# Layer 0's gelu on GpSimd, low-rank products ahead of a row spread, and output banks finished one by one

**Trace summary.** How to read it: one execution, slowest core, us unless ns; L and a number is a source line. 1 busy time by engine, 2 the same in 40 slices (tenths; PEclk the granted TensorE clock), 3 DMA queues, 4 the chain that set the end, 5 groups by cost and what they waited for, 6 DMA issues and landing times.

```text
span 2633.8 us, 43087 instructions
## 1 busy us (share of the span) xinstructions
PE 2548.5 (97%) x16165; PEld 2151.7 (82%) x16165; DVE 1931.5 (73%) x2697; ACT 1492.9 (57%) x2153; POOL 0.2 (0%) x4
## 2 busy tenths in 40 slices
PE   8789999989999999999999999999999999989998
PEld 7575998857888888888888888957999999866998
DVE  7765555767898989898998988677656655766555
ACT  5512334355788888888887886283443443355432
POOL 0000000000000000000000000000000000000000
PEclk9899999998999999999999999999999999999999
DMA  6626552585999999999999996202554552321541
GB/s 254 255 115 273 191 189 102 192 365 198 354 357 349 366 351 362 352 362 354 358 351 351 358 355 239 93 21 100 213 190 169 193 182 83 120 105 72 209 178 60
DMA packets 179291, 615.12 MB, mean 234 GB/s; under 512 B 13664, under 2 KB 71264, under 8 KB 157792
## 3 DMA queue, kind: packets, MB, share of 16 engines
q1 hardware_dynamic: 178592, 609.18, 62.9%
q10 hardware_dynamic: 576, 4.19, 0.5%
HBM read 612.28 MB, written 1.05 MB: 233 GB/s over the span
## 4 chain that ended last, share of the span: by engine, by line
PE 84%; DVE 9%; ACT 4%; DMA 2%; issue 1%; DVEq 0%; SPq 0%; ACTq 0%
PE psum L1934 8%; PE psum L1936 8%; PE psum L1935 8%; PE psum L387 6%; PE psum L389 6%; PE psum L388 6%; PE psum L1967 4%; PE psum L1965 4%; PE psum L1966 4%; PE psum L402 3%; PE psum L403 3%; PE psum L404 3%; DMA ring<-stream_dram 2%; PE psum L2368 1%; PE psum L745 1%; PE psum L1440 1%
## 5 line engine op out<-in xcount | busy, mean ns | idle before, releaser
L2156 DVE TENSOR_TENSOR r_high<-ring,r_high 128x1024 fp32r<-128x1024 f32 x672 | 795.3, 1220 | 60.1 <-ACT r_high L2059 44.1
L2059 ACT ACTIVATE r_high<-ring 128x1024 fp32r<-128x1024 f32 x672 | 704.6, 1062 | 69.0 <-PE psum L1936 50.6
L387 PE MATMUL psum<-r_low,r_high 128*128 128x256 f32 x1408 | 399.8, 284 | 1.3 <-DVE r_high L473 0.9
L389 PE MATMUL psum<-r_low,r_high 128*128 128x256 f32 x1408 | 398.4, 283 | 0.0
L1934 PE MATMUL psum<-r_high 128*128 128x512 f32 x896 | 358.5, 400 | 0.1
L1936 PE MATMUL psum<-r_high 128*128 128x512 f32 x896 | 349.7, 390 | 0.0
L1935 PE MATMUL psum<-r_high 128*128 128x512 f32 x896 | 349.2, 390 | 0.0
L473 DVE TENSOR_TENSOR r_high<-ring,r_high 128x1024 fp32r<-128x1024 f32 x264 | 307.0, 1217 | 9.3 <-ACT r_high L435 9.1
L388 PE MATMUL psum<-r_high 128*128 128x256 f32 x1056 | 298.8, 283 | 0.0
L447 ACT ACTIVATE arena<-psum 128x256 f32<-128x256 f32 x88 | 33.8, 384 | 440.8 <-PE psum L389 437.9
L387 PEld LDWEIGHTS psum<-r_low,r_high 128*128 128x128 f32 x1408 | 269.9, 192 | 6.4 <-DVE r_high L551 1.2
(11 more groups left out here) (577 smaller groups left out, 4539.5 us busy)
## 6 DMA issues: line engine op xcount, KB each, us to landing
ring<-stream_dram SPq DMA_DIRECT2D x160, 1536.0 KB, 6.6
ring<-stream_dram SPq DMA_DIRECT2D x224, 768.0 KB, 7.3
ring<-stream_dram SPq DMA_DIRECT2D x224, 512.0 KB, 6.1
ring<-stream_dram SPq DMA_DIRECT2D x224, 256.0 KB, 4.1
arena<-bias_dram ACTq DMA_DIRECT2D x2, 1024.0 KB, 8.2
pack<-pack_dram SPq DMA_DIRECT2D x1, 1664.0 KB, 16.8
const<-const_dram SPq DMA_DIRECT2D x1, 1060.0 KB, 13.3
x<-x_dram SPq DMA_DIRECT2D x1, 1024.0 KB, 4.8
```

Of the source, the lines that this page charges most:

```text
L387: pe.matmul(dst, hi, f["x_hi"][:, k, :], start=(k == 0), stop=False)
L389: ins = pe.matmul(dst, lo, f["x_hi"][:, k, :], start=False, stop=(k == KD - 1))
L2059: act.activation(dst, src, ACT.Copy).then_inc(sem("moe_w_hi"), 1)
L2156: ins = dve.tensor_tensor(lo, src, hi.bitcast(f32), SUB)
```

**Old kernel.**

| what | before |
|---|---|
| time, median of 3 runs | 2633.46 us |
| profiled execution, its own time | 2635.62 us |
| its span | 2633.8 us |
| PE / DVE / ACT / POOL busy | 2548.5 / 1931.5 / 1492.9 / 0.2 us |
| granted TensorE clock, whole span | 0.989 |
| granted clock, 40 to 80 us / 80 to 120 us | 1.00 / 0.76 |
| PE busy in 80 to 120 us | 25.87 of 40 us |

**Reference program.**

```python
def even_mixer(xn, w_in, ...):                      # layer 0
    proj = xn @ w_in                                # 1024 -> 2816
    lru_x, lru_g, rw = jnp.split(proj, [LRU_WIDTH, 2 * LRU_WIDTH], axis=-1)
    h = rg_lru(causal_dwconv(lru_x, conv_w, conv_b), ...)
    y_lru = jax.nn.gelu(lru_g) * h
    y_rwkv = rwkv7_mixer(rw, shift_mu, w0, w2, a0, a2, g2, k_k, k_a, r_k, gn_w, gn_b)
    return jnp.concatenate([y_lru, y_rwkv], axis=-1) @ w_out

def rwkv7_mixer(p, ...):
    ps = pf + (token_shift(pf) - pf) * mu
    r, k, v, xw, xa, xg = jnp.split(ps, idx, axis=-1)
    decay = jnp.exp(-jnp.exp(-jax.nn.softplus(-(w0 + jnp.tanh(xw) @ w2)) - 0.5))
    a = jax.nn.sigmoid(a0 + xa @ a2)                # low-rank products
    g = jax.nn.sigmoid(xg) @ g2
    kk = hs(k * k_k)
    kk = kk / jnp.maximum(jnp.linalg.norm(kk, axis=-1, keepdims=True), 1e-12)   # the norm
    k = k * (1.0 + (a - 1.0) * k_a)
    o = rwkv7_scan(rh, hs(decay), kh, vh, kk, hs(a))
    ...
```

**Patch.**

- The gelu of layer 0's gate and its product with the recurrence's output move from VectorE to GpSimd, into a buffer in `xc`; its sigmoid on ScalarE moves from before `rwkv_in_act` to behind it. The load of `xc` (the context) starts after that work instead of at the end of the input projection.
- TensorE runs projection slots 6 and 7 in a row and then the key sums; ScalarE evicts slot 6 ahead of the squared keys.
- The low-rank products (`w2a2`) go ahead of the spread of the key norms.
- Three projection pieces move ahead of the convolution on VectorE.
- In the split output projections four row blocks, not six, go by k over all banks; the last four are done bank by bank, each bank signals, and VectorE waits for each.

```diff
-        BY_BANK = 6
+        BY_BANK = 4
...
                     if j + 1 == NT and hf:
                         ins.then_inc(w_used[(f["n0"] + 2) % RING], 1)
-                    elif j + 1 == NT or hf:
+                    else:
                         ins.then_inc(sem("out_tile"), 1)
...
-                    if hf == 0 and (halves or j + 1 < NT):
+                    if each and 2 * j + hf < 2 * NT - 1 or hf == 0 and (halves or j + 1 < NT):
                         out_tile_dve(dve)
...
-            e_steps_dve(dve, 16, 21)
+            e_steps_dve(dve, 16, 24)
...
-            S(dve.tensor_tensor(u1, g, g, MUL))
-            S(dve.tensor_scalar(u1, u1, 0.044715, 1.0, MUL, ADD))
-            S(dve.tensor_tensor(u1, u1, g, MUL), "lru_dve")
...
-            dve.wait_ge(sem("lru_act"), 5)
-            S(dve.tensor_tensor(u2, u2, g, MUL))
-            S(dve.tensor_tensor(yT[:, 0:4, :], yT[:, 0:4, :], u2, MUL))
+        gelu = xc[:, 0:1024].rearrange("p (c t) -> p c t", c=4)
+
+        def lru_gelu_pool(pool):
+            def S(ins, name="pool_step"):
+                step(pool, ins, name)
+            g, y = pj[:, 4:8, 4:260], yT[:, 0:4, :]
+            pool.wait_ge(sem("e_proj_ev"), N_EIN)
+            S(pool.tensor_tensor(gelu, g, g, MUL))
+            S(pool.tensor_scalar(gelu, gelu, 0.044715, 1.0, MUL, ADD))
+            S(pool.tensor_tensor(gelu, gelu, g, MUL), "lru_pool")
+            pool.wait_ge(sem("lru_dve"), 5)
+            S(pool.tensor_tensor(y, y, g, MUL), "lru_pool")
+            pool.wait_ge(sem("lru_act"), 5)
+            S(pool.tensor_tensor(y, y, gelu, MUL), "lru_pool")
...
-            act.wait_ge(sem("lru_dve"), 5)
-            act.activation(u2, u1, ACT.Sigmoid, scale=2.0 * math.sqrt(2.0 / math.pi)).then_inc(sem("lru_act"), 1)
+            act.wait_ge(sem("lru_pool"), 1)
+            act.activation(gelu, gelu, ACT.Sigmoid, scale=2.0 * math.sqrt(2.0 / math.pi)).then_inc(sem("lru_act"), 1)
...
         def rwkv_in_pe(pe):
             ada_pe(pe, 0, ADA_0[0], ADA_0[1])
-            pe.wait_ge(sem("rw_dve"), RW_NORMED)
-            spread_rows_pe(pe, nrm[:, 0, :], 4, "head_sum")
             pe.wait_ge(sem("rw_act"), RW_LOW)
...
             ins.then_inc(sem("rw_gates"), 1)
+            pe.wait_ge(sem("rw_dve"), RW_NORMED)
+            spread_rows_pe(pe, nrm[:, 0, :], 4, "head_sum")
             pe.wait_ge(sem("rw_dve"), RW_KK)
...
                 act.wait_ge(sem("rw_tm"), j + 1)
+                act.wait_ge(sem("lru_pool"), 2)
...
+            pe.wait_ge(sem("lru_pool"), 3)
             part(0, 0)
...
-            e_proj_pe(pe, N_LRU, N_EIN - 1)
+            e_proj_pe(pe, N_LRU, N_EIN)
             rwkv_norm_pe(pe)
-            e_proj_pe(pe, N_EIN - 1, N_EIN)
             rwkv_in_pe(pe)
...
+            e_proj_act(act, 6, 7)
             rwkv_keys_act(act)
-            e_proj_act(act, 6, 7)
+            e_proj_act(act, 7, N_EIN)
             rwkv_norm_act(act)
-            e_proj_act(act, 7, N_EIN)
+            rwkv_in_act(act)
+            lru_gelu_act(act)
+            rwkv_act(act)
+            act.wait_ge(sem("lru_pool"), 3)
             act.dma_start(xc[:, :], ctx_in).then_inc(sem("ctx_in"), 16)
-            lru_gelu_act(act)
-            rwkv_in_act(act)
-            rwkv_act(act)
```

More of the change, by code:

```diff
@@ L694, in add_tile_dve, with out_x_dve @@
             step(dve, dve.tensor_tensor(dst[:, j, :], dst[:, j, :], src, ADD), "dve_step")
-        def out_x_dve(dve, n0, scale_row=None, tmp=None, bank=0, halves=True):
+        def out_x_dve(dve, n0, scale_row=None, tmp=None, bank=0, halves=True, each=False):
             for j in range(NT):
                 for hf in range(2):
-                    if hf == 0 and (halves or j + 1 < NT):
+                    if each and 2 * j + hf < 2 * NT - 1 or hf == 0 and (halves or j + 1 < NT):
                         out_tile_dve(dve)
@@ L979, in lru_dve @@
                                                u1[:, c, :], MUL, ADD), "lru_dve" if (n, c) == (3, 3) else "dve_step")
-            e_steps_dve(dve, 21, 37)
+            e_steps_dve(dve, 24, 37)
             dve.wait_ge(sem("lru_act"), 2)
@@ L995, in lru_dve @@
             for c in range(4):
-                S(dve.tensor_tensor_scan(yT[:, c, :], u4[:, c, :], u5[:, c, :], 0.0, MUL, ADD))
+                S(dve.tensor_tensor_scan(yT[:, c, :], u4[:, c, :], u5[:, c, :], 0.0, MUL, ADD),
+                  "lru_dve" if c == 3 else "dve_step")
             e_steps_dve(dve, 45, 56)
[L999 to L1003, removed]
-            S(dve.tensor_tensor(u1, g, g, MUL))
-            S(dve.tensor_scalar(u1, u1, 0.044715, 1.0, MUL, ADD))
-            S(dve.tensor_tensor(u1, u1, g, MUL), "lru_dve")
[L1008 to L1011, removed]
-            dve.wait_ge(sem("lru_act"), 5)
-            S(dve.tensor_tensor(u2, u2, g, MUL))
-            S(dve.tensor_tensor(yT[:, 0:4, :], yT[:, 0:4, :], u2, MUL))
+        gelu = xc[:, 0:1024].rearrange("p (c t) -> p c t", c=4)
[11 more added lines that the diff above has]
+            S(pool.tensor_tensor(y, y, gelu, MUL), "lru_pool")
         def lru_pe(pe):
@@ L1706, in diff_dve @@
             out_split_dve(dve, o_split, lambda: ada_mods_dve(dve, 1))
-            out_x_dve(dve, FIRST["o_out"])
+            out_x_dve(dve, FIRST["o_out"], each=True)
         def diff_act(act):
@@ L3346, in l1_dve @@
             spread_out_dve(dve, 4, l1_B)
-            out_x_dve(dve, FIRST["l1_out"], l1_B, l1_tmp)
+            out_x_dve(dve, FIRST["l1_out"], l1_B, l1_tmp, each=True)
         @block.sync
@@ L3423, in _ @@
             sp.wait_ge(sem("stored"), 16 * 2 * NT)
+        @block.gpsimd
+        def _(pool):
+            lru_gelu_pool(pool)
         @block.tensor
@@ L3521, in _ @@
             rwkv_keys_dve(dve)
-            lru_gelu_dve(dve)
-            lru_out_dve(dve)
             rwkv_in_dve(dve)
```

**Effect.** The change makes the kernel faster, by less than forecast: 2629.24 us (median of 20 runs, 2625.18 to 2636.00) against 2636.14 us (20 runs, 2632.44 to 2639.47). The profiled execution took 2629.21 us.

A forecast was written before the change was run, and what follows sets the result against it. Layer 0's mixer, about 80 to 126 us, was taken as bound by a chain of short dependent steps on three engines, not TensorE or DMA; -10.4 + 1.0, about -9 us, gives 2624.5 us, range 2619.5 to 2629.5.

The forecast's parts named there:

- 10.4 us gained in front of the next VectorE stage: Layer 0's mixer: with the gelu out of the chain, the next VectorE stage starts near 97.3 instead of 107.7 us.
- GpSimd has over 25 us and hides: Layer 0's mixer: GpSimd has over 25 us for its three first operations, so their time is hidden.
- a remote way to a slower kernel: GpSimd slows VectorE through shared memory access, context's load lengthens late weight slots: together over 10 us, 2639 us; slower 0.04.
- The tanh with a table load in the chain: Layer 0's mixer: last shift ends near 87.8 us; the tanh, with a table load, ends near 89.4.
- Low-rank products and spread cost 5.8 us as before: Layer 0's mixer, ahead of the next VectorE stage: both together cost what they cost before, 5.8 us.
- About 1.0 us given back by the sigmoid: Before the scan stage's first ScalarE copies (125.23 before): the gelu's sigmoid and table load, 2.3 us, delay them about 1.0.
- The context's load costs nearly nothing: The load moves to where DMA queues are idle before the late weight slots, so nearly nothing is lost.
- The banks bring next to nothing: Output banks ended singly bring next to nothing: VectorE already waits for TensorE's last bank, and TensorE's end stays.
- the 8.0 us of waiting: Output banks, before the change: VectorE waits for TensorE's last bank, 8.0 us in two places.

**Why the forecast was right in direction and wrong in size.**

The main cause of the measured gain is that the gelu left the serial chain of layer 0's mixer, together with the new order of work around the keys. With the gelu alone put back on VectorE the kernel took 2635.2 us (0.9994 of before), with the order alone put back 2632.5 us (0.9984), with both parts in place 2629.2 us (0.9975). How the gain splits between the two stays open: the times give the gelu more, while in the profiles, from the table load of the recurrence's exponential to the scaling of the decay, the gelu's move is worth 1.7 to 2.4 us and the order 2.7 to 3.3. The main cause of the missing part is that GpSimd's operations blocked VectorE's in the same chain: without the first four of them the kernel took 2625.3 us (0.9965), and the low-rank products began 4.0 us earlier.

- **10.4 us gained in front of the next VectorE stage: too large.** The stage that starts with the scaling of the decay began at 100.60 instead of 107.69 us, 7.1 us earlier, of which 1.9 are scatter of the start-up (slot 0's matmuls took 10.63 instead of 12.60 us with the same code). The change's own gain there is 5.2 us. Of the 5.2 that are missing from the forecast's 10.4, 4.1 are blocked shifts. The products and the spread were put 0.3 us too short. The four key scalings on VectorE, which now stand behind the spread, cost 0.6 us more than the activations that stood there before. Some 0.2 lie elsewhere. The order of the steps was as forecast: last slot at once, key sums at 83.60, the gelu out of the chain.
- **GpSimd has over 25 us and hides: the step that failed.** It has the time, but its operations are not free for others. Each of the first four, 1.10 to 2.40 us long, held up one VectorE operation until it was over: three of the token shifts that make the tanh's input ready took 2.01, 1.15 and 2.45 us for work of 0.50 each, and the clamp of the norms took 2.31 for 0.29. That is 6.1 us, and the 4.1 of the shifts lie in the chain. With the four left out all lengths fell back, and the mixer, from that table load to the norm behind it, took 160.6 us instead of 167.4. Of this 4.0 us are the shifts and 2.2 are TensorE's clock: with the blocked shifts TensorE idled 6.77 us before the low-rank products and ran them at a granted 0.50, without them it idled 2.65 us and ran them at 1.00, and products and spread took 3.9 us instead of 6.1. The forecast named the blocking, but only as a remote way to a slower kernel, and put it at nothing in its sum. The Trainium skill, page "SBUF — State Buffer", section "Who interferes with whom", says that VectorE and GpSimd take turns at a shared port pair under an exclusive lock, and that a VectorE instruction with two SBUF inputs, or one in a two-port mode, waits out a GpSimd instruction that reads SBUF. The traces agree: the blocked ones are the shifts (two tensors) and the clamp (a fast scalar form); with the old order put back, the reciprocal, with one tensor, kept 1.75 us beside a GpSimd product.
- **The tanh with a table load in the chain: the wrong load, and the sum right by luck.** The tanh's load (1.28 us, at 84.74) was over while ScalarE waited for the shifts, so it cost nothing. It did not bring the sigmoid, and a second one of 1.28 us, which the forecast didn't have, stands in the chain at 90.57. From the last shift's end to the first matmul behind it 2.2 us passed, and the forecast had 2.1. Before, the gelu's sigmoid had loaded a table that served both. With the sigmoid put first one load served both, and the low-rank products began at 91.10 instead of 92.33 us. The Trainium skill, page "ScalarE: Activation LUTs", section "Table sets: the hidden batching unit", lists the tanh in the exponential's set as well as in the sigmoid's. That fits.
- **Low-rank products and spread cost 5.8 us as before: as before, but 6.1.** They took 6.1 us after (92.33 to 98.43) and 6.1 before (99.88 to 105.98). Before and after, the first of the two comes behind an idle stretch of 7 us and runs partly at the lower of the clock's two levels, 1.2 GHz (granted 0.56 from 100 to 105 us before, 0.50 from 90 to 95 after): after, a pair of low-rank matmuls every 0.42 us where before, coming second, it was 0.21.
- **About 1.0 us given back by the sigmoid: nothing in this execution.** The sigmoid ended 1.35 us ahead of the transposes that the copies wait for. In three of the other kernels' executions, in which it stands at the same place, it was in the chain and held up the first copy by 0.2 us.
- **The context's load costs nearly nothing: right.** The wait for the late weight slots in the chain is 11.58 us after and 11.59 before.
- **The banks bring next to nothing: right as a sum, wrong as a reason.** The forecast had TensorE's end unmoved. The first split projection lost 1.2 us: TensorE now wants all pieces before the fifth row block and waited 1.0 us for VectorE. The second gained 1.6 us: there each half takes two VectorE operations, eight in a row before, which ended 3.2 us behind TensorE's last matmul; waiting for each bank leaves 1.5 us. The forecast took the 8.0 us of waiting for proof that VectorE keeps up. But they lay ahead of the first adds. With the banks alone put back the kernel took 2630.5 us (0.9978).

TensorE's wait in the first split projection, in the changed kernel's list of waits (for what, us in total, times, longest):

```profile
PE psum L643 <- DVE r_high L630: 1.0, 1, 1.0
```

and the end of the second one in VectorE's timeline, an idle 1.31 us before the last bank's product and its add:

```profile
2418.72 0.69 DVE L686 TENSOR_TENSOR arena<-psum,arena 128x512 f32<-128x512 f32 x1 [1.31 <-PE psum L645]
2419.44 0.69 DVE L688 TENSOR_TENSOR x<-x,arena 128x512 f32<-128x512 f32 x1
```

The account of the 6.4 us between the two profiled spans, from points found in both traces: 1.9 us start-up, 5.2 mixer, 0.3 up to the first split projection, -1.2 there, -1.3 from there to the second one, +1.6 there: 6.4 us with the rounding. Part of the -1.3 is seen in the last layer, where TensorE's clock is at 0.83 from 2300 to 2310 us and VectorE waits 2.66 us for one root instead of 1.15. Why the clock fell there wasn't tried.

**What to carry to other kernels.**

An idle GpSimd is no free engine: while it reads SBUF, VectorE operations with two SBUF tensors or a fast scalar form can wait for a whole GpSimd instruction (here shifts of 0.50 us took up to 2.45, a scalar form of 0.29 took 2.31). Put its work beside stretches where VectorE idles, or reads PSUM or one tensor, not into the latency chain that it is meant to relieve. A longer wait in such a chain can also cost TensorE its clock: here the same products and spread took 6.1 us behind 6.77 us of idling and 3.9 behind 2.65. In four more kernels with this order, which idled 5.36 to 8.17 us there, the products ran partly or wholly at the lower clock too. When an activation is moved, look at which table it leaves behind for its successors. And read waiting time by where it lies: idle time ahead of the first of a row of adds doesn't tell that the last ones keep up.

**What the runs showed of the hardware.**

- TensorE's granted clock in this stretch of short steps differs from one kernel and execution to the next (100 to 110 us: 1.00, 0.83 and 1.00; 110 to 120 us: 1.00, 0.88 and 0.83, in the changed kernel, with the sigmoid first, and with the banks as before). The same four products take 1.99 or 3.44 us by it. Steps of 1 us in such a chain can't be read from one profile.
- Slot 0's 48 matmuls, the same code in all kernels, took 10.63 and 10.67 us in two executions read, 12.60 and 12.45 in two others: the longest single one was 483 to 522 ns in three executions and 792 to 796 in five.
- A VectorE sum with one input in PSUM isn't held up: the 128x1024 one at 116.23 takes 1.22 us beside GpSimd's last product (116.63 to 119.00), as it took 1.23 before. With the low-rank sigmoid put ahead of the tanh, GpSimd's product began earlier than the sum (116.95 to 119.31, the sum at 117.14), and the sum took 1.22 us too.
- Behind a stall of 2.55 us TensorE's last projection slot of the kernel before ran at a granted 0.53 (85.5 to 91 us): its 24 matmuls took 5.4 us, one every 0.21 or so. In the changed kernel, without the stall, the same 24 ran at 1.00, one every 0.12 us, and took 3.0. That is part of what the new order brings.
